# Sparse attention on one core: transposes of unit u-1 issued ahead of the value products of unit u-2

## The edit

TensorE's order in a turn was scores(u), values(u-2), transposes(u-1); it becomes scores(u), transposes(u-1), values(u-2). No instruction, buffer or wait is added or taken away, and the orders of VectorE and ScalarE stay.

```diff
             for u in range(NU + 2):
                 if u < NU:
                     scores(u)
+                if 1 <= u < NU + 1:
+                    transposes(u - 1)
                 if u >= 2:
                     if u == 2:
                         pe.wait_ge(ones_ok, 1)
                     values(u - 2)
-                if 1 <= u < NU + 1:
-                    transposes(u - 1)
```

## The program it belongs to

```python
logits = jnp.einsum("bqhd,bqkhd->bhqk", qb, k_sel) * att_scale
logits = jnp.where(valid[:, None], logits, -jnp.inf)
p = jax.nn.softmax(logits, axis=-1)
return jnp.einsum("bhqk,bqkhd->bqhd", p.astype(v.dtype), v_sel)
```

## The kernel as it stood

| What | Value |
|---|---|
| time, median of 3 (lowest, highest) | 1617.84 us (1617.71, 1618.36) |
| profiled execution: its own time | 1616.13 us |
| profiled execution: its span | 1614.4 us |
| PE, DVE, ACT busy, whole span | 1451.6, 988.9, 671.1 us |
| attention, 205.20 to 259.30 us: PE busy | 45.52 us of 54.10 |
| the same: DVE, ACT busy | 40.27, 24.08 us |
| the same: granted TensorE clock | 0.97 |
| idle PE time ahead of the value products (L748) | 13.0 us put to DVE L782, 6.1 us to DVE L789 |

### One profiled run, no edit

One profiled execution on the slowest core, in us unless ns is written; L12 is line 12 of the kernel. 1 busy time (PEld: TensorE's weight loads), 2 busy tenths in 40 slices (PEclk: granted clock), 3 DMA queues, 4 the chain that ended last, 5 costly groups with the idle time before them and its releaser, 6 DMA issues. The chain is left out here.

```text
span 1614.4 us, 26911 instructions
## 1 busy us (share of the span) xinstructions
PE 1451.6 (90%) x10237; PEld 954.5 (59%) x10237; DVE 988.9 (61%) x1308; ACT 671.1 (42%) x739; POOL 282.6 (18%) x242
## 2 busy tenths in 40 slices
PE   4999988989996399999999999999999999999990
PEld 4898853577754366566565564664665655646650
DVE  3589975765343867566565665675665656656744
ACT  4543354232213336346355354463463553544520
POOL 3002302314001012121121120220211211202200
PEclk9999998889997599999999999999999999999995
DMA  4222101000102589999999999999999999999976
GB/s 137 79 79 80 40 1 63 2 4 3 69 14 69 221 319 422 420 420 419 422 411 402 422 415 407 421 412 412 415 402 422 415 402 420 418 406 422 402 322 265
DMA packets 86195, 455.81 MB, mean 282 GB/s; under 512 B 13413, under 2 KB 27806, under 8 KB 36882
## 3 DMA queue, kind: packets, MB, share of 16 engines
q1 hardware_dynamic: 77808, 437.99, 67.2%
q0 software_dynamic: 7392, 16.79, 2.7%
q10 hardware_dynamic: 930, 0.10, 0.0%
HBM read 447.23 MB, written 16.78 MB: 287 GB/s over the span
## 5 line engine op out<-in xcount | busy, mean ns | idle before, releaser
L2276 DVE TENSOR_TENSOR weights_lo<-weights_raw,weights_hi 128x2048 fp32r<-128x2048 f32 x192 | 430.3, 2288 | 145.5 <-ACT weights_hi L2203 143.7
L2203 ACT ACTIVATE weights_hi<-weights_raw 128x2048 fp32r<-128x2048 f32 x192 | 357.8, 1905 | 44.8 <-DMA weights_raw<-in_exp_w_down 31.3
L2103 PE MATMUL bank<-weights_hi,gathered_parts 128*128 128x512 f32 x1024 | 256.8, 393 | 3.0 <-DVE gathered_parts L2283 3.0
L2123 PE MATMUL bank<-weights_raw,gathered_small 128*64 128x512 f32 x1024 | 230.3, 597 | 0.0
L2103 PEld LDWEIGHTS bank<-weights_hi,gathered_parts 128*128 128x128 f32 x1024 | 192.0, 189 | 52.3 <-issue 9.4
L2045 POOL TENSOR_TENSOR small<-small 128x1 f32<-128x1 f32 x48 | 57.2, 1192 | 821.8 <-DVE out_rows L2372 581.3
L2103 PE MATMUL bank<-weights_hi,activation_parts 128*128 128x512 f32 x512 | 138.3, 414 | 21.3 <-ACT weights_hi L2203 21.0
L2123 PEld LDWEIGHTS bank<-weights_raw,gathered_small 128*64 128x64 f32 x1024 | 69.3, 137 | 129.4 <-issue 125.5
L2103 PE MATMUL bank<-weights_lo,gathered_parts 128*128 128x512 f32 x512 | 137.3, 390 | 0.0
L2103 PEld LDWEIGHTS bank<-weights_hi,activation_parts 128*128 128x128 f32 x512 | 94.9, 195 | 54.7 <-ACT weights_hi L2203 30.6
L2123 PE MATMUL bank<-weights_raw,activation_small 128*64 128x512 f32 x512 | 120.4, 602 | 0.0
(11 more groups left out here) (458 smaller groups left out, 2075.6 us busy)
## 6 DMA issues: line engine op xcount, KB each, us to landing
weights_raw<-in_exp_w_gu SPq DMA_DIRECT2D x256, 1024.0 KB, 12.6
weights_raw<-in_exp_w_down SPq DMA_DIRECT2D x128, 1024.0 KB, 12.7
ring<-in_w_in SPq DMA_DIRECT2D x13, 1024.0 KB, 5.2
weights_raw<-y_rows SPq DMA_DIRECT2D x16, 512.0 KB, 9.7
w<-in_w_out SPq DMA_DIRECT2D x4, 1024.0 KB, 6.5
h<-in_x SPq DMA_DIRECT2D x4, 512.0 KB, 5.2
xn_rows<-xh SPq DMA_DIRECT2D x4, 512.0 KB, 2.6
out<-h SPq DMA_DIRECT2D x4, 512.0 KB, 6.1
```

Of the source, the lines that this page charges most:

```text
L2103: mm = MM(o[:, :], stationary, w[:, q, c0 + j * 512:c0 + (j + 1) * 512], start=first, stop=False)
L2123: mm = MM(o[SB * i:SB * (i + 1), :], stationary, w[:, 512 * i:512 * (i + 1)], start=first, stop=False)
L2203: C(w_hi[:, s % 4, :], raw8[:, j, :], ACT.Copy).then_inc(hi_ok, 1)
L2276: V.tensor_tensor(w_lo[:, s % 4, :], raw8[:, j, :], w_hi[:, s % 4, :].bitcast(F32), ALU.subtract).then_inc(lo_ok, 1)
```

## A guess before measuring

The prediction took a VectorE chain, not TensorE, as the stage's limit: 4.0 us of transposes plus 2.4 of gaps, 6.4, and perhaps 0.4 of later start, taken as 6.0, for 1623.8 us (range 1621.0 to 1626.3).

## On the chip

The kernel needs nearly the same time, 0.47% more.

| | before | changed |
|---|---|---|
| median of 6 runs each | 1617.94 us (1617.42 to 1619.23) | 1625.47 us (1620.95 to 1627.89) |
| ratio, 95% interval | | 1.0047 (1.0035 to 1.0058) |
| profiled execution, its span | 1614.4 us | 1620.2 us |
| attention, first logits weight load to first DMA issue behind it | 54.42 us (205.17 to 259.59) | 60.01 us (204.90 to 264.91) |

What follows compares the result with a forecast made beforehand.

Steps and rivals of the forecast that it cites:

- the later start: First value products of the attention stage: they follow transposes waiting for the second unit's exponentials, so start perhaps 0.4 us later.
- The limit of the stage: Attention stage: a chain through VectorE, not TensorE, sets the four-block turn, 1.93 us value products plus 2.10 us chain, 4.03 us.
- The idle time of TensorE: Four-block turn: TensorE was said to idle 0.78 us in front of the value products, other work running in the chain's shadow.
- The growth of a turn: Attention turns: each grows by half its transposes (0.43, 0.32, 0.21, about 0.1 us for four to one blocks), probably plus 0.17 us.
- The sum: Whole stage: fourteen distances between value products add 4.0 us, gaps 2.4 more, 6.4 in all; start perhaps 0.4; 6.0 taken.
- The cut from 6.8 to 6.0: Stage total: less than the whole gap of 0.17 us a turn may show, so 6.0 us was taken.
- what follows shifts with it: Behind the attention stage: it ends behind its last product with a barrier, so the rest moves by the stage's predicted 6.0 us.
- The strongest way to the other side: Four-block turn: idle TensorE time fits both heads' transposes, turn about 0.1 us shorter, 1616.5 us; chance of faster 0.03.

## Afterwards

### Why the prediction held in direction and range, and what it missed

**The cause.** The change put the transposes of the next unit ahead of the value products, and so the second head's came to stand between VectorE's copy of that head's earlier transposes and the value products. They write the bank which that copy reads, so they start when it ends, and the value products, which were ready at that moment, come 0.59 us later in a four-block turn (4.61 us a turn against 4.03). From the first two-block value products to the last ones the stage grew from 37.78 to 42.57 us. With a second bank for these transposes, and the changed order kept, the same stretch took 37.87 us; with only the first head's moved, 38.11 us. That is the main cause shown from two sides: of 4.79 us, 4.70 and 4.46 go away. With the later start (0.42 us) and 0.4 us of growth in the turns ahead, the whole stage grew by 5.6 us, of the 7.5 us by which the median rose.

**The limit of the stage** was named as the chain through VectorE: invert, multiply, copy the second head's transposes, next value products. As a limit it is borne out: the kernel before took 4.03 us a turn also where no logits were left, and with that copy put ahead of the division, and nothing else but a second buffer for the inverted sums, the kernel fell to 0.9952 of its time with the old TensorE order and to 0.9965 with the changed one. The Trainium skill, "PSUM — Partial Sum Buffer", section "Engine vs sequencer instructions", states that VectorE's queue is strictly first in, first out. The traces agree: the copy starts 1.20 us behind the inversion's start (250.11 to 251.31 us), though its transposes were issued in the turn before (247.51 us).

**The idle time of TensorE** was misread. The prediction had TensorE idle for 0.78 us ahead of the four-block value products. That figure is the idle time of the weight loads. The matmuls of the logits, issued at 246.86 us, take 1.13 us by the profile's modelled ends and reach to 247.99, where the value products start at 247.93. The busy times of PE, PEld, DVE, ACT and POOL in that turn and in the next, which has no logits, in the kernel before, and then in the four-block turn with logits of the kernel with the changed order and the copy first:

```profile
243.90:247.93 4.03, 4.03 (x46) 2.92 (x44) 3.15 (x7) 1.93 (x3) 0.00 (x0) 1.00 0.01 4
247.93:251.97 4.04, 3.02 (x42) 2.62 (x41) 3.16 (x7) 1.93 (x3) 0.00 (x0) 1.00 0.00 0
```

```profile
240.47:244.45 3.98, 3.98 (x45) 2.88 (x44) 3.07 (x8) 1.81 (x4) 0.00 (x0) 1.00 0.01 4
```

So in a four-block turn with logits the chain (4.03 us) and TensorE's own work (3.98 us) were equal within 0.05 us, and "TensorE is not the limit" holds by that much only. The idle times that the table of the kernel before puts in one row are of two kinds as well. In the whole stage the weight loads idled 13.0 us ahead of the value products, the matmuls 6.1 us:

```profile
PEld bank L748 <- DVE xt L782: 13.0, 14, 1.2
```

The forecast did not need the 0.78 us, since the added wait lengthens the chain whether TensorE idles ahead of it or not.

**The growth of a turn** was put at half of its transposes plus a gap of 0.17 us: 0.60 us with four blocks, 0.49 with three, 0.38 with two. Measured: 0.58, 0.46 and 0.35. Each is 0.02 to 0.03 us less, as the value products themselves issue that much faster when TensorE comes to them without idling (1.90 us against 1.93).

**The later start** of the first value products was put at 0.4 us. Measured from the first logits: 3.24 us against 2.82, so 0.42.

**The sum.** 6.0 us was predicted, and the stage of the first trace grew by 5.59 us. Forecast was 6.4 for the turns and 0.4 for the start; the growth of the distances was 5.16 us (48.01 to 53.17 us from first to last value products). Of the 1.2 us between 6.4 and 5.2, 0.9 lie in two turns: there the kernel before ran partly at the lower clock (0.72 granted between 212 and 218 us) and took 2.81 and 2.78 us, and the changed kernel's first trace at full clock 2.67 and 2.81, where 0.38 us of growth each had been summed. The other 0.4 us are the 0.02 to 0.03 us by which a turn grew less. The cut from 6.8 to 6.0 was a guess for another reason (gaps that might not show in full), so that it came close to 5.6 was in part luck.

**What failed** is the step from the stage to the time: "what follows shifts with it", which took the rest as fixed. The median grew by 7.5 us, 1.5 more than the 6.0 predicted (in a second set of runs, with its own runs of the kernel before, by 10.1 us, ratio 1.0061, 1.0038 to 1.0084), and the changed kernel's runs spread over 6.9 us (1620.95 to 1627.89). Traced again, the unaltered changed kernel had a stage of 61.3 us instead of 60.0, all of the difference in the first turns, where the granted clock was 0.64 and not 1.00. Behind the stage the spans of the eight traces differ by up to 3.4 us (1354.8 to 1358.2 us), the two of the unaltered kernel before by 2.8 (1354.8 and 1357.6), without a pattern that follows the change. So some 5.6 to 6.9 us of the loss are located, in the stage. The rest is not. In that second set all four kernels lay higher in time against the kernel before than their stages say, by 2.3 to 3.4 us: the changed kernel 10.1 against 6.9 us, with only the first head's transposes moved 5.4 against 3.1, with two banks 4.0 against 1.7, with the copy first -3.8 against -7.2. As the kernel with the shortest stage has the largest surplus, the surplus doesn't grow with the cost in the stage; its cause is open. Whether the changed order also brings the low clock on more often is open: a stretch of 6 us with a granted clock of c has 12 x (1 - c) us at half clock, which between 206 and 224 us gives none and 7 us for the two traces of the changed kernel, 14 us with only the first head's transposes moved, 10 us with two banks, 3 us in each of the two traces of the kernel before, and none in the two kernels with the copy first, of which one has the changed order. These eight traces do not settle it.

**The strongest way to the other side** was that the idle time in front of the value products has room for both heads' transposes. With one bank a head they are not ready in time. With two banks for the second head they were: the four-block turn was 4.03 us, and it did not get shorter than before, since the VectorE chain stayed as it was and TensorE's own work fills all but 0.05 us of such a turn.

### What to carry to other kernels

Idle time ahead of an operation is only usable by work that is ready while it lasts: before moving work into it, look whether that work waits for the same release that ends the idle time. Here half of it did, and so it was put behind the release, on the critical chain, at its full price plus the gap between groups. Look also at which idle time the trace shows: the weight loads idled 0.78 us in a turn in which the matmuls were busy throughout. The cure was on the other engine: its program had the copy that TensorE waits for behind a division whose result TensorE needs only one unit later. The swap gained 0.35 to 0.5%, where the reordering lost 0.5 to 0.6%. It gained most in the smaller turns and in those without logits, and 0.02 to 0.05 us in a four-block turn with logits (4.01 and 3.98 us against 4.03), where TensorE's own work is the next limit.

### What the runs showed of the hardware that was not expected

TensorE's granted clock fell to half in the same place of the stage in some executions and not in others. The place is the one-block and first two-block turns, where the matmuls idle for a larger share than in the turns behind: in the kernel before they were busy for 4.15 of 6.00 us from 206 to 212 us, ahead of the fall, and for 4.84 from 218 to 224. The same idling did not always bring the clock down: in the changed kernel's first trace the matmuls were busy for 4.27 of 6.00 us from 206 to 212 us, and the clock stayed at 1.00. In two traces of the changed kernel the granted clock was 1.00 and 0.64 between 212 and 218 us. The same turn, from the third to the fourth value products, took 2.67 us at full clock and 3.38 us at the lower one (granted 1.00 and 0.50 over the turn), a quarter more. The weight loads at both its ends, first of the changed kernel's first trace, then of its second:

```profile
213.26 0.20 PEld L748 LDWEIGHTS bank<-ring,w 128*64 128x64 f32 x4
...
215.93 0.20 PEld L748 LDWEIGHTS bank<-ring,w 128*64 128x64 f32 x4 [0.17 <-issue]
```

```profile
214.25 0.30 PEld L748 LDWEIGHTS bank<-ring,w 128*64 128x64 f32 x4 [0.22 <-issue]
...
217.63 0.30 PEld L748 LDWEIGHTS bank<-ring,w 128*64 128x64 f32 x4 [0.33 <-issue]
```

The Trainium skill, "TensorE: Matmul & The Clock Gate", section "What's actually happening", states that one and the same kernel can measure a different number of cold matmuls, those at the lower clock, from run to run, by its phase at the kernel's start. The two traces of the changed kernel agree, here in the middle of a kernel; the two of the kernel before (0.72 both times) show no such difference.

The same program with nothing changed gave times from 1613.6 to 1623.8 us in 13 executions on one chip, and the longer ones had, by and large, the lower mean granted clock (0.952 at 1613.64 us, 0.943 at 1623.83 us). For effects of a few us, distances in the trace at full clock told kernels apart to 0.1 us where the medians could not.
